# An eight-core encoder trunk: two differences of the pooling moved on VectorE, and a root kept in PSUM

## What was changed

- The differences of chunks 0 and 1 (`vec_sub`), which stood at places 16.8 and 18.8, stand right behind the final operations of chunks 6 and 7 on VectorE. GpSimd's second window sum of chunk 7 and of chunk 4, which waited for those final operations, now waits for the difference behind them.
- ScalarE writes the root `r3` over banks 6 and 7 rather than into the SBUF buffer `hf`; VectorE's eight products read it there, and the two banks come free with the eighth product, where before they came free when ScalarE had read them.
- The first sum of `s4` moves from place 27.4 to 27.9, the last from 29.2 to 28.9; the squares, the root `r4` and the normalised output `h2` are put earlier in name as well.

```diff
-SQ4_T = (26.9, 27.4, 27.4, 27.9, 27.9, 28.4, 28.4, 28.9)
-S4_T = (27.4, 27.9, 27.9, 28.4, 28.4, 28.9, 28.9, 29.2)
+SQ4_T = (26.9, 27.4, 27.4, 27.4, 27.9, 27.9, 28.4, 28.4)
+S4_T = (27.9, 27.9, 27.9, 27.9, 28.4, 28.4, 28.9, 28.9)
...
-        self.act_root(self.span([6, 7], n), self.hf[0][:, 0:n], (("r3", li, r), self.freed(("S3", li, r))), 1.0 / D)
+        self.act_root(self.span([6, 7], n), self.span([6, 7], n), (("r3", li, r), []), 1.0 / D)
...
-        yield from self.side.until(base + 29.3)
+        yield from self.side.until(base + 28.95)
         act.wait_ge(self.mm_done, ("s4", li, r, 7))
...
-        yield from self.side.until(base + 16.8)
-        self.vec_sub(li, r, 0, self.ev[4])
         yield from self.side.until(base + 17.8)
         self.vec_fin(li, r, 6, self.sbw, 16, self.hf[0], 16, self.pool_done, ("win", li, r, 6, 3))
-        yield from self.side.until(base + 18.8)
-        self.vec_sub(li, r, 1, self.ev[5])
+        self.vec_sub(li, r, 0, self.ev[4])
         yield from self.side.until(base + 19.8)
         self.vec_pool_h(li, r, 4, self.hf[0], 16)
         yield from self.side.until(base + 20.8)
         self.vec_fin(li, r, 7, self.sbw, 16, self.hf[1], 16, self.pool_done, ("win", li, r, 7, 3))
+        self.vec_sub(li, r, 1, self.ev[5])
...
-            self.vdid(dve.two(self.ev2[i][:, 0:n], self.ev2[i][:, 0:n], self.hf[0][:, 0:n], ALU.mult), ("xm2", li, r, i))
+            more = self.freed(("S3", li, r)) if i == 7 else []
+            self.vdid(dve.two(self.ev2[i][:, 0:n], self.ev2[i][:, 0:n], self.span([6, 7], n), ALU.mult),
+                      ("xm2", li, r, i), *more)
             if i > 1 and i % 2 == 0:
                 self.vec_x2(li, r, i - 1, a, b)
         self.vec_x2(li, r, 7, a, b)
-        yield from self.side.until(base + 29.45)
+        yield from self.side.until(base + 28.95)
...
                 if c == 7 and k == 1:
-                    pool.wait_ge(self.vec_done, ("pooled", li, r, 6))
+                    pool.wait_ge(self.vec_done, ("pooled", li, r, 0))
                 if c == 4 and k == 1:
-                    pool.wait_ge(self.vec_done, ("pooled", li, r, 7))
+                    pool.wait_ge(self.vec_done, ("pooled", li, r, 1))
```

## What the kernel has to compute

```python
def pool_mixer(h, pool_w, pool_scale):
    for gi, w in enumerate((2, 4, 8, 16)):            # 256 channels each
        xg = h[..., gi * 256:(gi + 1) * 256]
        cs = jnp.pad(jnp.cumsum(xg, axis=1), ((0, 0), (1, 0), (0, 0)))
        mean = (cs[:, hi] - cs[:, lo]) / cnt          # window [t - w/2, t + w/2)
        outs.append(jnp.einsum('bsc,cd->bsd', mean - xg, pool_w[gi]))
    return jnp.concatenate(outs, axis=-1) * pool_scale

mix = pool_mixer(rmsnorm(x, g[0]), pool_w[o], pool_scale[o])   # odd layers
x = x + rmsnorm(mix, g[1])
y = conv_ffn(rmsnorm(x, g[2]), ffn_w_up[i], ffn_conv_w[i], ffn_w_down[i])
x = x + rmsnorm(y, g[3])
```

## Baseline

| | before |
| --- | --- |
| median of 3 runs | 3109.54 us (3109.5 to 3112.48) |
| profiled execution, its own time | 3112.52 us |
| its span, slowest core | 3110.9 us (cores 3104.6 to 3110.9) |
| granted TensorE clock, mean of a core | 0.976 to 0.978 |
| TensorE busy | 2848.5 us (92%) |
| VectorE busy | 1995.0 us (64%) |
| ScalarE busy | 1704.5 us (55%) |
| GpSimd busy | 1318.9 us (42%) |
| the chain that ended last | TensorE 65%, VectorE 18%, ScalarE 9%, GpSimd 4%, issue 2% |

### Profiler output for the unedited kernel

How to read it: one execution, slowest core, us unless ns; L and a number is a source line. 1 busy time by engine, 2 the same in 40 slices (tenths; PEclk the granted TensorE clock), 3 DMA queues, 4 the chain that set the end, 5 groups by cost and what they waited for, 6 DMA issues and landing times.

```text
span 3110.9 us, 43956 instructions; the slowest of 8 cores (3104.6 to 3110.9 us)
## 1 busy us (share of the span) xinstructions
PE 2848.5 (92%) x18431; PEld 1608.7 (52%) x18520; DVE 1995.0 (64%) x2439; ACT 1704.5 (55%) x2219; POOL 1318.9 (42%) x1168
## 2 busy tenths in 40 slices
PE   4799988999998998999968999889999999899996
PEld 1233323666565665666633333246665666566664
DVE  4565565747789585846565565557485868958282
ACT  3576775536454554545436776745355645454342
POOL 2312155725456363525242114456273645635251
PEclk8899999999999999999999999999999999999998
DMA  6211212666656564666612112236665665557684
GB/s 155 41 31 31 42 34 38 112 111 102 107 95 105 88 110 86 104 115 102 117 38 48 32 31 48 41 55 115 104 113 90 107 105 95 102 104 145 108 145 90
DMA packets 73302, 267.60 MB, mean 86 GB/s; under 512 B 7824, under 2 KB 7952, under 8 KB 73104
## 3 DMA queue, kind: packets, MB, share of 16 engines
q0 software_dynamic: 61632, 241.20, 46.5%
q1 hardware_dynamic: 11472, 23.58, 2.5%
HBM read 497.53 MB, written 8.39 MB: 163 GB/s over the span
## 4 chain that ended last, share of the span: by engine, by line
PE 65%; DVE 18%; ACT 9%; POOL 4%; issue 2%; DMA 1%; SPq 0%; DVEq 0%; ACTq 0%; POOLq 0%
PE ps L247 65%; DVE tmp L261 8%; DVE hT L261 4%; ACT pt L253 3%; POOL xT L257 2%; DVE at L261 1%; ACT tmp L252 1%; POOL hT L257 1%; ACT L253 1%; DVE at L273 1%; DVE ev L261 1%; DMA xT<-xT 1%; ACT hT L252 1%; ACT ps L253 1%; POOL sq L257 0%
## 5 line engine op out<-in xcount | busy, mean ns | idle before, releaser
L247 PE MATMUL ps<-hT,w 128*128 128x342 bf16 (+6 forms) x9484 | 1544.1, 320 | 68.1 <-DVE tmp L261 35.7
L247 PEld LDWEIGHTS ps<-hT,w 128*128 128x128 bf16 x9536 | 921.1, 98 | 665.5 <-issue 78.6
L261 DVE SCALAR_TENSOR_TENSOR tmp<-ps,prm,tmp 128x682 f32<-128x682 f32 (+4 forms) x1056 | 969.2, 926 | 374.8 <-ACT tmp L252 355.1
L252 ACT ACTIVATE tmp<-ps,prm 128x682 f32<-128x682 f32 (+4 forms) x528 | 436.2, 829 | 641.9 <-PE ps L247 640.1
L247 PE MATMUL ps<-act,w 128*128 128x342 bf16 (+5 forms) x4224 | 646.7, 309 | 12.2 <-DVE act L261 10.6
L253 ACT ACTIVATE pt<-ps,cst 128x1024 bf16<-128x1024 f32 x512 | 537.8, 1115 | 168.5 <-PE ps L247 168.5
L247 PEld LDWEIGHTS ps<-act,w 128*128 128x128 bf16 x4224 | 412.3, 98 | 218.4 <-DVE act L261 13.4
L257 POOL TENSOR_TENSOR act<-tmp,tmp 128x682 bf16<-128x682 f32 (+4 forms) x252 | 413.5, 1641 | 176.5 <-ACT tmp L252 175.2
L293 POOL DMA_DIRECT2D w<-w_up x264 | 152.5, 578 | 398.2 <-PE ps L247 356.7
L252 ACT ACTIVATE sqa<-ps 128x340 bf16<-128x340 f32 (+3 forms) x192 | 87.3, 455 | 362.2 <-PE ps L247 362.2
L252 ACT ACTIVATE tmp<-tmp 128x682 f32<-128x682 f32 (+4 forms) x264 | 201.9, 765 | 19.6 <-DVE tmp L261 19.3
(11 more groups left out here) (111 smaller groups left out, 2339.2 us busy)
## 6 DMA issues: line engine op xcount, KB each, us to landing
w<-w_up POOLq DMA_DIRECT2D x264, 512.0 KB, 5.7
w<-w_dn POOLq DMA_DIRECT2D x96, 704.0 KB, 7.1
w<-w_out POOLq DMA_DIRECT2D x32, 512.0 KB, 5.2
w<-w_in POOLq DMA_DIRECT2D x22, 512.0 KB, 5.5
xT<-xT SPq DMA_DIRECT2D x3, 2048.0 KB, 27.6
cos<-cosT SPq DMA_DIRECT2D x12, 256.0 KB, 2.9
wp<-w_pool POOLq DMA_DIRECT2D x6, 512.0 KB, 6.3
yT<-xT SPq DMA_DIRECT2D x8, 343.5 KB, 3.5
```

What stands on the lines that cost most here:

```text
L247: return self.ride(self.e.matmul(out, lhsT, rhs, start=start, stop=stop), last)
L252: return self.ride(self.e.activation(out=out, in_=in_, func=func, scale=scale), last)
L261: return self.ride(self.e.scalar_tensor_tensor(out=out, in0=in0, scalar=scalar, in1=in1, op0=op0, op1=op1), last)
```

## Measured

The kernel needs nearly the same time, 0.32% less.

The changed kernel took 3102.93 us in the median of nine runs, 3096.79 in the quickest; the kernel before took 3113.01 us in the runs beside it, 3109.5 in the quickest. The ratio is 0.9968 with a 95% interval of 0.9956 to 0.998: 10 us faster. Runs in which the cores of one die had a clearly lower granted clock throughout are left out of that ratio and of those further down.

The account below looks back on a forecast made before the run. TensorE was taken as nearly always busy, held by VectorE in up steps and the chain behind the map's root in down steps. 21 us off and 14 on, rounded outward to 9 faster: 3100 us, 3086 to 3110 in 8 of 10.

Parts of the forecast that it names:

- its two terms: Up steps: 3.5 us off for each of six side jobs, 21 us; down steps: 2.3 us more each, 14 us on.
- A difference costs 0.9 us instead of up to 6: Up steps, VectorE: each difference behind the change should take about 0.9 us, where six took 1 to 6 us each.
- The held differences cost TensorE 4 us per side job: Up steps: 4 us of TensorE's 4.41 us wait won back, some 0.5 us given back, 21 us off over six.
- Each difference finds GpSimd waiting: Up steps: behind the change each difference finds GpSimd waiting and should take about 0.9 us.
- The products from PSUM take 0.92 us each beside GpSimd's adds: Down steps, VectorE: 0.92 us each; eight products and three adds about 10 us, banks 6 and 7 free near 1053.
- That stop costs 2.3 us per side job: Down steps: TensorE stands some 3.4 us for banks 6 and 7 instead of 1.14; 14 us more in all.
- Nothing is won at r4 and h2: Down steps: root r4 and h2 keep their order on ScalarE and VectorE, so nothing is won there.
- The strongest way to the other side: Down steps: products alternate with GpSimd's adds, banks free near 1057, TensorE stands 7 us per side job, 3126 us; slower: 0.08.

## Afterwards

### Why the prediction was right, and which steps were off

The main cause: the change has two effects that partly cancel. VectorE's two differences of each side job are no longer held behind GpSimd's work, which gave 24 us (3086.6 us with the differences moved and nothing else, against 3110.7 before). The map's root now keeps two PSUM banks until its eighth product, and TensorE, whose sums of squares need these banks at their new place, stands for them in each of six side jobs, which cost 15 us (3125.6 us with the root in PSUM and the new places alone). What is left is the 10 us by which the kernel got faster, 3102.93 us against the 3100 forecast. That the forecast came so near is partly luck: its two terms gave 21 and 14 us, 7 us in all, which it rounded up by 2 us without a price for them, and both terms had errors inside that cancelled, as said below.

- **A difference costs 0.9 us instead of up to 6.** Right: 0.86 to 0.87 us, where there were 6.03 us while GpSimd worked on.
- **The held differences cost TensorE 4 us per side job; with 0.5 us given back, 21 us in all.** The mechanism was right and the term too small: the parts with up steps became 27 us shorter, and the kernel with the differences moved and nothing else was 24 us faster. It isn't 4 us in each: the six side jobs, read over the last ten up steps and on to the first product with the root, became 6.2, 5.1, 4.3, 6.2, 0.7 and 3.3 us shorter. In the fifth the held difference had taken 3.85 us and TensorE had stood only 1.94 us for it. The prediction left TensorE's clock out: behind the stop of 4.41 us the kernel before ran 3.4 us at a granted clock of 0.58, which is 1.4 us of work lost (3.37 x 0.42), and after the change neither the stop nor the fall is there. It also left out what meets it: TensorE reaches the end of the up steps earlier and stands there for VectorE's last product of the MLP, 2.75 us instead of 1.64, and its clock over the 11 us around that stop was 0.69 on one core, where it had been 1.00. With all of this the mean gain is about 4 us per side job.
- **Each difference finds GpSimd waiting, and that is why it is quick.** This step failed in four of the six side jobs. With GpSimd's added wait taken out again and the place kept, the differences of the second and third range took 0.86 us all the same, and those stretches got 1.0 us shorter, not longer. What counts there is which of the two engines starts first. Behind an operation that GpSimd awaits, VectorE does, by 0.16 us, and it is GpSimd's sum that takes 1.90 instead of 1.34 us. In the first range of each layer the step held: a copy of one column comes first, GpSimd starts 0.01 us ahead, the difference takes 2.05 us without the wait, and the wait is worth 2.9 us of the side job. The Trainium skill, page "SBUF — State Buffer", section "Who interferes with whom", says that a VectorE instruction with two SBUF inputs contends with a GpSimd instruction that reads SBUF, and that the order of issue decides which of them blocks. In these cases, 0.86 us for the difference that started first and 2.05 us for the one that started second, the trace agrees. At the old place VectorE was held 6.03 us, over three of GpSimd's operations, none longer than 1.64 us, which is more than the end of the one that had started first; there the measurement decides.
- **The products from PSUM take 0.92 us each beside GpSimd's adds, and the eighth ends 10 us after the first began.** Right in kind, a little long: 0.80 to 0.85 us each and 8.75 us for eight products and VectorE's three adds between them. So TensorE stood 2.65 us there, not 3.4, and 2.25 to 2.65 us over the six side jobs.
- **That stop costs 2.3 us per side job, 14 us in all.** It was 15.0 us, by two errors that cancel. The stretch from the first product with the root to h2 became 1.6 us longer by the stop alone (22.0 to 23.6), 9.6 us in six; and in 27 of the 48 such stretches of the eight cores the granted clock fell to half behind it (0.51 over 2.43 us), which added another 1.6 us each, 5.4 us per core. With the first sums one half step later neither appeared, the stretches were 21 us but for one on two cores whose clock was low, and the kernel took 3079.55 us in its quickest run.
- **Nothing is won at r4 and h2.** Right: the order on the engines is the same, and ScalarE begins the root r4 0.42 us behind its last eviction of the same half step in both kernels.
- **The strongest way to the other side: the products from PSUM still alternate with GpSimd's adds, TensorE stands 7 us in each side job, 3126 us.** It didn't occur: three products took 2.42 us without a gap, with GpSimd's add running beside them, and TensorE stood 2.65 us.

Behind the same stop of 2.65 us the granted clock was 1.00 on one core and 0.51 on another. The Trainium skill, page "TensorE: Matmul & The Clock Gate", Part 1, says that the gate passes all of the clock's pulses or half of them, and that the same kernel shows a different number of matmuls at half the clock from run to run. The trace agrees with the two levels; that they differ for the same work is seen here from core to core of one run.

### What to carry to other kernels

Where VectorE works in SBUF beside a GpSimd that has work queued, put its operation right behind one that GpSimd waits for anyway. Look in the timeline at which of the two then starts first: where VectorE did, a further wait on GpSimd's side cost 1.0 us; where a copy of 0.15 us came between and GpSimd did, the further wait gave 2.9 us. An operand such as this root, kept in PSUM, let VectorE's readers run in 0.80 to 0.85 us each beside GpSimd's adds, where they had taken up to 2.3, but it keeps its banks until the last reader: move the next user of those banks, which stands in TensorE's order, behind that reader. And price a TensorE stop such as these of 2.65 us with the clock behind it as well: here the clock could cost as much again as the stop.

### What the hardware did that was not expected

- A stop of TensorE of 2.65 us was followed by half the clock on some cores and by the full clock on others, in one execution and with the same program: 25.2 against 23.6 us for the stretch. After 4.41 us it was 0.58 over the next 3.4 us; after 1.1 us, the wait in the down steps before, it stayed at 1.00 in all 48 stretches.
- VectorE was passed over by three GpSimd operations in a row (6.03 us), but by only one with the difference at its new place and no added wait (2.05 us), after which GpSimd's next was held (1.84 instead of 1.34 us). What makes the difference wasn't tried and stays open.
